# Half rows by expert in a buffer that also takes the result, in a streaming encoder with 32 experts

### What is the reference?

```python
def _hmoe(x, g, w_router_group, w_router_expert, w_gate, w_up, w_down):
    xn = _rmsnorm(x, g).reshape(b * l, dm)
    ...
    top_v, top_i = lax.top_k(le_sel, TOP_K_INNER)            # two experts of 32 for each token
    ...
    for e in range(N_EXPERTS):
        h = jax.nn.silu(xn @ w_gate[e]) * (xn @ w_up[e])     # 1024 -> 512
        y = y + combine[:, e:e + 1] * (h @ w_down[e])        # 512 -> 1024
    return x + y.reshape(b, l, dm).astype(x.dtype)
...
    return _rmsnorm(x, g_final), ...
```

### Which lines change?

The rows of each expert are gathered by themselves, as 128 half rows of 2 KB in the layout of a result, into one of four buffers. The result is formed on top of them (twice the weight times the product, plus the row), scattered from there, and the buffer then takes a later expert's rows. As each token goes to two experts, the sum of its two parts holds twice the residual, so the residual is not loaded again; `EPS` and the gain are scaled to suit. `y_parts` lies in two parts by choice and is zeroed early in the kernel by ten DMAs. The last expert's rows are not scattered: a 0/1 matrix `picks` takes them from their buffer into the sums. Three of the five row tiles are summed by VectorE, two by TensorE; `g_final` is loaded as one row and spread by TensorE.

```diff
-END_ORDER = (4, 0, 1, 2, 3)
+END_ORDER = (0, 1, 4, 2, 3)
+SUMMED = (0, 1, 4)
...
+ROW_BUFS = 4
...
-        xg = at(O_XG, D)
-        xg_t = at(O_XGT, D).rearrange("p (k t) -> p k t", k=KD)
+        rows = [at(o, F) for o in (O_XG, O_XG + F, O_YSB, O_YSB + F)]
+        xg_t = [at(O_XGT + n * F, F).rearrange("p (k t) -> p k t", k=KD) for n in range(2)]
...
 # sync queue
-            sp.wait_ge(x2_stored, 16 * TT)
+            sp.wait_ge(gu_done, NE - 2)
             sp.wait_ge(down_done, NE - 3)
-            sp.dma_start(ring[9].rearrange("p (i d) -> p i d", i=4),
-                         x2_rows[0:SEQ].rearrange("(i p) d -> p i d", p=P)).then_inc(x2_back, 16)
-            sp.dma_start(x2_end[4][0:DEC], x2_rows[SEQ:NT]).then_inc(x2_back, 16)
-            sp.dma_start(g_end, a["g_final"].rearrange("(o d) -> o d", o=1).to_broadcast((P, D))).then_inc(g_in, 16)
+            sp.dma_start(g_row, a["g_final"].rearrange("(o d) -> o d", o=1)).then_inc(g_in, 16)
...
 # GpSimd, early
+            pool.wait_ge(w_stream[0], 16)
+            span = 9 * F
+            for k in range(2):
+                by_part = y_parts[k * PART:k * PART + 9 * P].rearrange("(p n) c -> p (n c)", p=P)
+                for c in range(0, span, D):
+                    w = min(D, span - c)
+                    pool.dma_start(by_part[:, c:c + w], zeros[:, 0:w]).then_inc(parts_zeroed, 16)
...
 # GpSimd, expert stage
-            gather(0)
-            pool.wait_ge(xt_done, 2)
-            gather(1)
-            for e in range(NE):
-                j = e // 2 + 2
-                if e % 2 == 0 and j < NP:
-                    pool.wait_ge(xt_done, j + 1)
-                    gather(j)
+            for e in range(ROW_BUFS):
+                gather(e)
+            for e in range(NE - 1):
+                n = e + ROW_BUFS - 1
...
                 pool.wait_ge(y_ready, e + 1)
                 pool.indirect_dma_start(
                     out=y_parts, out_offset=bass.IndirectOffsetOnAxis(ap=y_row[:, e:e + 1], axis=0),
-                    in_=y_sb[e % 2], in_offset=None, bounds_check=4 * NT - 1, oob_is_err=False).then_inc(y_stored[e % 2], 16)
+                    in_=rows[e % ROW_BUFS], in_offset=None, bounds_check=2 * PART - 1,
+                    oob_is_err=False).then_inc(y_stored[e % ROW_BUFS], 16)
+                if ROW_BUFS <= n < NE:
+                    pool.wait_ge(y_stored[n % ROW_BUFS], 16 * (n // ROW_BUFS))
+                    gather(n)
...
 # VectorE
-            def result(par, done, scale):
+            def result(par, buf, done, scale):
                 dve.wait_ge(down_done, done)
-                dve.tensor_scalar(y_sb[par], ps[:, 6 + par, :], scale, None, ALU.mult).then_inc(y_ready, 1)
+                dve.scalar_tensor_tensor(out=rows[buf], in0=ps[:, 6 + par, :], scalar=scale, in1=rows[buf],
+                                         op0=ALU.mult, op1=ALU.add).then_inc(y_ready, 1)
...
+            for n, i in enumerate(SUMMED):
+                y_i = y_end[i][:ROWS[i]]
+                dve.wait_ge(y_back[i], 16)
+                dve.tensor_tensor(y_i[:, 0:D], y_i[:, 0:D], y_i[:, D:2 * D], ALU.add).then_inc(pair_sum, 1)
+            for n, i in enumerate(SUMMED):
+                r = ROWS[i]
+                dve.wait_ge(pair_sum, n + 1)
+                dve.wait_ge(picked, n + 1)
+                y_i = y_end[i][:r, 0:D].rearrange("p (h n) -> p h n", h=2)
+                dve.tensor_tensor(y_i, ps[:r, END_BANK[i]:END_BANK[i] + 2, :], y_i, ALU.add).then_inc(rows_summed, 1)
...
 # TensorE
+            def turn_x(buf, bank):
+                blocks = rows[buf].rearrange("t (q k) -> t k q", k=KD)
                 for k in range(KD):
+                    for half in range(2):
+                        part = slice(half * TILE, (half + 1) * TILE)
+                        last = pe.matmul(ps[part, bank, k * TILE:(k + 1) * TILE], blocks[part, k, :], ident[part, part],
+                                         start=True, stop=True)
                 last.then_inc(xt_done, 1)
...
-                gate_up(e % 2, xg_t[:, :, e % 2 * TILE:(e % 2 + 1) * TILE], weights(e, 0), weights(e, 1), piece_of(e))
-                if e % 2 and e + 1 < NE:
-                    j = e // 2 + 1
-                    pe.wait_ge(xg_in[j % 2], 16 * (j // 2 + 1))
-                    turn_x(P)
+                gate_up(e % 2, xg_t[e % 2], weights(e, 0), weights(e, 1), piece_of(e))
+                if e + 1 < NE:
+                    n = (e + 1) % ROW_BUFS
+                    pe.wait_ge(xg_in[n], 16 * ((e + 1) // ROW_BUFS + 1))
+                    turn_x(n, (e + 1) % 2)
...
+            for i in SUMMED:
+                pick(i, True).then_inc(picked, 1)
+            for i in END_ORDER[len(SUMMED):]:
                 if i == 3:
-                    pe.wait_ge(y_all, 1)
...
+                    pe.wait_ge(rows_summed, 1)
                 pe.wait_ge(y_back[i], 16)
-                add(i, y_end[i][:, 0:D], False, False)
-                add(i, y_end[i][:, D:2 * D], False, True).then_inc(sum_done, 1)
+                add(i, y_end[i][:, 0:D], True)
+                add(i, y_end[i][:, D:2 * D], False)
+                pick(i, False).then_inc(sum_done, 1)
```

More of the change, by code:

```diff
@@ L28 @@
 OUT_ORDER = (4, 0, 1, 2, 3)
-END_ORDER = (4, 0, 1, 2, 3)
+END_ORDER = (0, 1, 4, 2, 3)
+SUMMED = (0, 1, 4)
+END_BANK = (0, 2, 4, 0, 6)
 IN_PIECES = 3
@@ L47 @@
 NOV = NE * EXTRA * TILE
-SKIP = 16384
+PART = 2048
+SKIP = 16384 + 1536
+ROW_BUFS = 4
 HALF = NT // 2
@@ L130, in encoder_step @@
         ps = ctx.enter_context(nc.psum_tensor("ps", [P, 8, 512], F32))
-        x2_rows = nc.dram_tensor("x2_rows", (NT, D), F32).ap()
-        y_parts = nc.dram_tensor("y_parts", (4 * NT, F), F32).ap()
+        x2_rows = nc.dram_tensor("x2_rows", (2 * NT, F), F32).ap()
+        y_parts = nc.dram_tensor("y_parts", (2 * PART, F), F32).ap()
         ov_rows = nc.dram_tensor("ov_rows", (NOV, 4), F32).ap()
@@ L217, in encoder_step @@
         ring = [at(o, SLOT) for o in RING]
-        xg = at(O_XG, D)
-        xg_t = at(O_XGT, D).rearrange("p (k t) -> p k t", k=KD)
+        rows = [at(o, F) for o in (O_XG, O_XG + F, O_YSB, O_YSB + F)]
+        xg_t = [at(O_XGT + n * F, F).rearrange("p (k t) -> p k t", k=KD) for n in range(2)]
         gu_rows = [at(O_GU + n * F, F) for n in range(2)]
         h = [at(o, 4 * TILE).rearrange("p (k t) -> p k t", k=4) for o in O_H]
[L222 to L225, removed]
+        y_end = [ring[9 + i // 2][:, i % 2 * 2 * D:(i % 2 + 1) * 2 * D] for i in range(4)] + [ring[8][:, 0:2 * D]]
+        g_row, g_end = ring[8][0:1, 2 * D:3 * D], ring[8][:, 3 * D:4 * D]
+        token_no, picks = ring[3][:, 0:NT], ring[3][:, NT:2 * NT]
         junk2 = ring[1][:, 0:D]
@@ L261, in encoder_step @@
         unused, ids = small(NE), small(NE)
-        y_row, x_row = small(NE).bitcast(I32), small(NP).bitcast(I32)
+        y_row, x_row = small(NE).bitcast(I32), small(NE).bitcast(I32)
         slot_w = small(2, NE)
@@ L304, in encoder_step @@
         outs_done = sem("outs_done")
-        xg_in = [sem("xg_in0"), sem("xg_in1")]
+        xg_in = [sem(f"xg_in{n}") for n in range(ROW_BUFS)]
         w_arr = [sem(f"expert_w_in{n}") for n in range(NS)]
@@ L311, in encoder_step @@
         silu_ready, h_ready, down_done, y_ready = sem("silu_ready"), sem("h_ready"), sem("down_done"), sem("y_ready")
-        y_stored = [sem("y_stored0"), sem("y_stored1")]
+        y_stored = [sem(f"y_stored{n}") for n in range(ROW_BUFS)]
         ov_x, ov_w, ov_y = sem("overflow_x_in"), sem("overflow_w_in"), sem("overflow_y_stored")
@@ L316, in encoder_step @@
         ov_done, ov_seen, y_all = sem("overflow_done"), sem("overflow_seen"), sem("y_all")
-        x2_back, y_back = sem("x2_back"), [sem(f"y_back{i}") for i in range(TT)]
-        sample_sum, sum_done, squares3, mean3, root3, final_ready = sem("sample_sum"), sem("sum_done"), sem("squares3"), sem("mean3"), sem("root3"), sem("final_ready")
+        y_back = [sem(f"y_back{i}") for i in range(TT)]
+        parts_zeroed, token_no_ready, picks_ready = sem("y_parts_zeroed"), sem("token_no_ready"), sem("picks_ready")
+        g_spread, g_ready = sem("g_final_spread"), sem("g_final_ready")
+        pair_sum, picked, rows_summed = sem("pair_sum"), sem("last_rows_picked"), sem("rows_summed")
+        sum_done, final_ready = sem("sum_done"), sem("final_ready")
         def psum_waits(eng, name):
@@ L354, in expert_w, with scatters @@
             return ring[l % NS].rearrange("p (k n) -> p k n", k=4 if kind == 2 else KD), w_arr[l % NS], 16 * (l // NS + 1)
+        def scatters(n):
+            return len(range(n, NE - 1, ROW_BUFS))
         def overflow(eng, body, first=None):
@@ L500, in _ @@
             sp.wait_ge(y_all, 1)
-            for par in range(2):
-                sp.wait_ge(y_stored[par], 16 * NP)
+            for n in range(ROW_BUFS):
+                sp.wait_ge(y_stored[n], 16 * scatters(n))
+            by_token = y_parts.rearrange("(k t h) n -> t k (h n)", k=2, h=2)
             for i in END_ORDER:
```

(203 more changed lines are left out.)

6 lines of the change are left out of this document (4 added, 2 removed).

### What does the profiler show before the change?

How to read it: one execution, slowest core, us unless ns; L and a number is a source line. 1 busy time by engine, 2 the same in 40 slices (tenths; PEclk the granted TensorE clock), 3 DMA queues, 4 the chain that set the end, 5 groups by cost and what they waited for, 6 DMA issues and landing times.

```text
span 873.8 us, 9601 instructions
## 1 busy us (share of the span) xinstructions
PE 781.1 (89%) x3736; PEld 430.1 (49%) x3737; DVE 310.2 (35%) x818; ACT 136.1 (16%) x274; POOL 129.4 (15%) x220
## 2 busy tenths in 40 slices
PE   4999999999999999889999779778977977979876
PEld 3888888778877455533333323223333332323222
DVE  4799789624565544621111101101101110111115
ACT  5110021331221332300000000000000000000013
POOL 3000027740233100001111000101001000010100
PEclk9999999999999999989999989889889998989999
DMA  9357034071500980859999999999999999999955
GB/s 289 77 162 134 0 116 119 30 259 63 192 1 1 371 357 25 313 215 374 429 425 428 427 424 426 428 428 425 426 427 426 427 428 425 425 420 408 411 212 245
DMA packets 49056, 253.81 MB, mean 290 GB/s; under 512 B 17637, under 2 KB 18489, under 8 KB 36434
## 3 DMA queue, kind: packets, MB, share of 16 engines
q1 hardware_dynamic: 42050, 239.80, 68.7%
q0 software_dynamic: 6672, 12.86, 4.2%
q10 hardware_dynamic: 288, 0.53, 0.2%
HBM read 246.44 MB, written 14.58 MB: 299 GB/s over the span
## 4 chain that ended last, share of the span: by engine, by line
PE 61%; DMA 30%; SPq 4%; DVE 2%; issue 1%; ACT 1%; POOL 0%; POOLq 0%; DVEq 0%; ACTq 0%
DMA arena<-in_w_exp_up 26%; PE ps L1840 14%; PE ps L1553 13%; PE ps L1616 11%; PE ps L1855 7%; PE ps L1713 6%; SPq L479 3%; PE ps L1927 2%; DMA x_rows<-arena 1%; DMA arena<-in_x_prompt 1%; PE ps L1653 1%; PE ps L1646 1%; PE ps L1524 1%; PE ps L1830 1%; PE ps L1847 1%
## 5 line engine op out<-in xcount | busy, mean ns | idle before, releaser
L1840 PE MATMUL ps<-arena 128*64 128x512 f32 x1024 | 253.3, 650 | 57.3 <-DMA arena<-in_w_exp_up 57.3
L1840 PEld LDWEIGHTS ps<-arena 128*64 128x64 f32 x1024 | 82.5, 149 | 205.6 <-issue 197.2
L1855 PE MATMUL ps<-arena 128*64 128x512 f32 x512 | 116.4, 595 | 2.0 <-DVE arena L1451 2.0
L1553 PE MATMUL ps<-arena 128*128 128x272 f32 x480 | 110.8, 393 | 0.0
L1616 PE MATMUL ps<-arena 128*128 128x272 f32 x448 | 105.7, 394 | 1.8 <-DVE arena L1226 0.9
L1553 PEld LDWEIGHTS ps<-arena 128*128 128x128 f32 x480 | 91.0, 190 | 18.6
L1616 PEld LDWEIGHTS ps<-arena 128*128 128x128 f32 x448 | 83.8, 190 | 22.3 <-DVE arena L1226 2.6
L1455 DVE TENSOR_SCALAR arena<-ps,arena 128x512 f32<-128x512 f32 x32 | 24.0, 751 | 199.1 <-PE ps L1855 199.1
L1420 DVE TENSOR_TENSOR arena<-ps,arena 128x1024 f32<-128x1024 f32 x15 | 18.4, 1225 | 180.3 <-PE ps L1830 180.3
L873 DVE TENSOR_TENSOR arena<-arena 128x256 f32<-128x256 f32 (+11 forms) x217 | 74.6, 344 | 13.5 <-ACT arena L782 3.9
L823 ACT ACTIVATE arena<-ps,arena 128x512 f32<-128x512 f32 x32 | 22.0, 687 | 312.7 <-PE ps L1840 312.7
(11 more groups left out here) (234 smaller groups left out, 552.1 us busy)
## 6 DMA issues: line engine op xcount, KB each, us to landing
arena<-in_w_exp_gate SPq DMA_DIRECT2D x29, 2048.0 KB, 42.4
arena<-in_w_exp_up SPq DMA_DIRECT2D x29, 2048.0 KB, 32.2
arena<-in_w_exp_down SPq DMA_DIRECT2D x29, 2048.0 KB, 37.6
arena<-in_w_in SPq DMA_DIRECT2D x6, 2048.0 KB, 8.9
arena<-in_w_exp_gate SPq DMA_DIRECT2D x12, 512.0 KB, 12.4
arena<-in_w_exp_up SPq DMA_DIRECT2D x12, 512.0 KB, 18.7
arena<-in_w_exp_down SPq DMA_DIRECT2D x6, 1024.0 KB, 18.8
arena<-in_x_prompt SPq DMA_DIRECT2D x8, 512.0 KB, 9.1
```

The source lines that it names most:

```text
L1553: last = pe.matmul(dst[:, hh, 0:HALF], w[:, k, m * P:(m + 1) * P], rhs[:, k, hh * HALF:(hh + 1) * HALF], start=(k == 0), stop=(k == kk - 1))
L1840: last = pe.matmul(ps[n * TILE:(n + 1) * TILE, 2 + par, :], x_t[:, k, :], w[:, k, :], start=(k == 0), stop=(k == KD - 1))
L1855: last = pe.matmul(ps[half * TILE:(half + 1) * TILE, 6 + par, :], h[par][:, k, :], w_down[:, k, half * F:(half + 1) * F], start=(k == 0), ...
```

### How fast was the old version?

| what | value |
| --- | --- |
| time, median of 3 (lowest, highest) | 874.28 us (873.77, 875.94) |
| the profiled execution: its own time, its span | 875.38 us, 873.8 us |
| granted TensorE clock, mean of the span | 0.961 |
| TensorE busy, whole span | 781.1 us (89%) |
| 420 to 620 us: TensorE busy, granted clock, DMA | 173.66 of 200 us, 0.92, 427 GB/s |
| 842 to 874 us: TensorE busy, VectorE busy, DMA | 21.13 us, 13.61 us, 218 GB/s |
| L1840 waiting for weights, 420 to 817 us | 56.4 us, 20 times |
| gather (L608), issue to landing, 420 to 817 us | 10.7 us median (9.7 to 11.7) |
| turning one pair's rows (L1830, 8 products) | 1.09 us |

### What happened to the run time?

The edit cost 15.9% of the run time.

The changed kernel takes 1013.05 us (median of 4, 1007.73 to 1015.72) against 874.06 us for the kernel before: 1.1585 times as long, 95% interval 1.1561 to 1.161. Its profiled execution took 1007.73 us, with a span of 1006.2 us.

What follows compares the result with a forecast made beforehand. The prediction took the weight stream to bound the expert stage at 14.8 us per expert, with the new loop lengthening that to 16 to 17 us. Terms: 874 + 30 - 13 = about 890 us; predicted 888 us, range 858 to 906.

Steps and rivals of the forecast that it cites:

- what a late gather would cost: Expert stage: a gather landing later than 6.7 us lengthens each expert's turn beyond 14.8 us; estimated +25 to +35 us over the stage.
- the ring of weights: Expert stage: TensorE lags until the prefetched weight buffers are full, then idle gaps on the DMA engines hurry the gathers.
- some recovery there: Last three experts: with no weights moving, TensorE was to recover a little; no separate size given.
- Three terms of the loop: Expert stage, one expert's turn: gather landing 8 to 9 us, turning rows some 1.2 us, down product 3.6 us.
- Landing: Expert stage: time for an expert's gather to land, taken as 8 to 9 us, with a scatter ahead in its queue.
- Turning: Expert stage: TensorE turning an expert's gathered rows before its down product, taken as some 1.2 us.
- The down product: Expert stage: TensorE's down product for one expert, taken as 3.6 us from the profile before.
- A fourth term: Expert stage: delay from issue of a scatter to issue of the next gather behind it, taken as about 1.7 us.
- The terms without the landing: Expert stage: one turn from down product to next down product, leaving out the gather's landing time, put at 8.1 us.
- the whole sum: Whole kernel: 874 + 30 - 13 = about 890 us, with 888 us given as the prediction.
- The end: After the last result: scatter, reload and sums leave the path, some 19 us instead of 32, so -13 us.
- The prediction's way to a faster kernel: Expert stage: gathers of 2 KB rows land in about 6 us, so only the end counts, 861 us; chance of faster 0.34.

### Why was the prediction wrong?

It forecast 888 us; the kernel took 1013 us. The direction was right and the size far off.

**The main cause.** The gather for expert n was put behind the result of expert n-3, and TensorE needs its rows one turn later: gather, turning, down product, result, scatter and next gather became a loop with a turn of 20.3 us, where the weights alone allow 14.8 us. 5.5 us for some 27 experts is about 148 us; the last down product ended 143.6 us later than before. Moving the gather ahead of the wait for that result, and nothing else, brought the kernel from 1013 to 873.3 us, 0.9991 of the time before (0.9975 to 1.0006), and the distance between scatters back to 14.85 us.

**The step that failed: what a late gather would cost.** The prediction said that the gather had to land within 6.7 us, that it would take 8 to 9 us, and that the loop would be 16 to 17 us. Such a loop, 1.3 to 2.3 us too long, costs 35 to 62 us over 27 turns. The prediction then let the ring of weights and idle gaps on the DMA engines take back part of it, and came to 25 to 35 us over the stage. While the loop ran at 20.3 us nothing was taken back. The gaps are there: in a turn at 608 to 636 us, 5.4 us ran at a DMA share of 0.32. But they lie after the gather has landed. The three weight loads of a turn start when a down product ends, the same event that releases result, scatter and gather, so the gather at 618.60 us was in the middle of 6 MB asked for at 615.8 to 616.6. The median landing was 9.9 us in the stage; the first gather of the stage, with the DMA engines 0.14 busy, took 2.9 us. Only in the last three turns did gathers land in 6.6 to 7.0 us, and a turn took 17.0 to 17.4 us. The prediction expected some recovery there because no weights would move, but the DMA engines were 0.98 busy or more.

**Three terms of the loop were too small.** This is most of the miss: the loop came out 3.3 to 4.3 us longer than the 16 to 17 us expected, some 100 us over 27 turns, where the part to be taken back was worth some 20. Landing was put at 8 to 9 us and measured 9.9; with the gather issued ahead of the scatter it landed in 7.9 us, and the kernel took 917.9 us. Turning was put at 1.2 us and measured 2.2: 16 products stand in the trace as 32 records of 64x64, where the 8 transposes of a pair stood as 8 of 128x128. The down product was put at 3.6 us and measured some 5.4: after 5 us without work TensorE's granted clock was 0.50 in the turning and 0.68 in the down product. With products filling most of the wait, the down product took 3.6 us again in 18 of 23 turns, and the kernel 985.3 us. A fourth term was too large, from scatter to gather 1.7 us against 1.3. (The terms without the landing add up to 8.0 us, not 8.1, and the whole sum to 891 us, not 888; neither matters here.)

The Trainium skill, "TensorE: Matmul & The Clock Gate", section "Part 1: The HAM clock gate", says that the array's clock goes from 2.4 to 1.2 GHz when the engine has been idle. This trace agrees: the granted clock of 0.50 in the turning behind the wait is the lower of the two levels, and 1.00 stood in the 7.1 us of products ahead of the wait.

The Trainium skill, "DMA: Bandwidth & Descriptors", section "Queues, rings and completion order", says that each DMA engine goes round its queues a packet at a time. The traces fit that but do not show the turns: issued ahead of the scatter, a gather on GpSimd's queue lands in 7.9 us beside the sync queue's weights; the first gather of the stage, with the DMA engines 0.14 busy, took 2.9 us.

**The end came out near the forecast, and then did not count.** The prediction took 13 us off the end. After the last down product the kernel before took 32.6 us and the changed one 21.4, 11.2 less. But with the loop undone the kernel was still no faster than before: its end took 21.8 us, with the reload of the parts landing 4.8 us after the last result and not under the products, and its last down product came 9.3 us later. With the weights through, TensorE bounds the last experts at 13.35 us each, 2.07 us of it the finer turning; the spread of the gain and a slower last down product add to it. The prediction's way to a faster kernel, 861 us with the gathers in time, had no term for this. These shares are read from the trace; none was taken away by itself.

### What carries over to other kernels?

When a buffer is given a second use, write down the loop that its reuse closes, from a product through its store and the next load back to the same product, and compare its length with the stage's bound, at loaded landing times. An excess is paid in every turn: here the prefetch ring of the weights did not absorb it, and idle time on the DMA engines does not help when it falls after the transfer that needs it. Here four buffers were enough once the gather was issued when its buffer came free, not behind the next result.

### What did the runs show of the hardware that was not expected?

A small indirect gather lands in 2.9 us on quiet DMA engines, in 7.9 us with weights streaming, and in 9.9 us with weights and one scatter ahead of it in its own queue. That is not the whole rule: in the last three turns of the changed kernel, behind a scatter and with the DMA engines 0.98 busy or more, it landed in 6.6 to 7.0 us. The weights came in loads of 512 KB and 1 MB there, not of 2 MB; whether that is the reason was not tried. Turning 128 half rows by 16 products on 64x64 corners takes 2.07 us at a granted clock of 1.00, nearly four times the 0.55 us that each expert's share of a 128-row turning took before. How much of that is the plain product, with two records for each, and how much the smaller corners, was not tried.
